# Block two's attention inputs reordered: query latents handled between key/value units, evictions shared by two engines

### What does this kernel compute?

```python
u_l, cq_l, ckv_l, kr_l = mixer_inputs(x * (1 + sc1) + sh1, w_in)     # one product, split in four
_, _, ckv_c, kr_c = mixer_inputs(ctx * (1 + sc1c) + sh1c, w_in)      # 256 context tokens
q = rms_norm(cq_l, q_norm_g) @ w_uq           # 384 -> 8 heads x (64 + 32 rope)
kv = rms_norm(ckv, kv_norm_g) @ w_ukv         # 256 -> 8 heads x (64 keys + 64 values), 768 tokens
p = softmax(q_nope @ k_nope.T + q_rope @ k_rope.T, scaled)
attn = p @ v
a, gte = split(u_l); conv = dwconv(a * sigmoid(gte), dw_w, dw_b)     # 31 taps, 512 channels
y = concat([silu(layer_norm(conv)), attn]) @ w_o + b_o
```

### What was edited?

The context's activation tiles are turned after convolution tiles 4 and 5 instead of before tiles 2 and 3, and scaled and split after the second gate. The key/value product waits for the query latents' squares only at its two context tiles. The query latents are evicted before the cast of the last key/value weight unit, normed alone, and turned after the second and third units of the key/value product; the query product follows the key/value product at once, in two halves around the key/value turns. ScalarE and VectorE each evict one of the two heads of a key pair. Rope of the queries is done in two halves of four heads, and the head turns stand half before and half after the value product. VectorE's taps are placed in other groups between the low parts. All four first units of the output projection (`wo2`) are cast and split directly ahead of attention. The arithmetic is the same.

```diff
# TensorE
 for f in range(2, 8):
-    if f < 4:
-        turn(t_c2, lambda k, t: Cx[:, t, k * P:(k + 1) * P], 4 * f - 4, 2, 4 * f - 8, 4)
-    else:
+    if f >= 4:
         pe.wait_ge(cv_v, f // 2 - 1)
     feature_tile(UNITS["conv_in"] + f, (UNITS["conv_in"] + f) % SLOTS, f % 4, XH, XL)
+    if f in (4, 5):
+        turn(t_c2, lambda k, t: Cx[:, t, k * P:(k + 1) * P], 4 * f - 12, 2, 4 * f - 16, 4)
 pe.wait_ge(t_c2.scaled, t_c2.base + KD)
 token_chunk(UNITS["q_in"], 4, XH, XL, n=QL)
+def q_turned(k):
+
+    if k == 0:
+        pe.wait_ge(lat_n, NT)
+    if k == 2:
+        pe.wait_ge(t_q2.scaled, t_q2.base + 1)
+    for t in range(NT):
+        m = pe.transpose(psum(q_bank[k])[:, t * P:(t + 1) * P], U[:, t, k * P:(k + 1) * P], ident[:, :])
+    m.then_inc(t_q2.turned, 1)
-pe.wait_ge(q_sq, NT)
-pe.wait_ge(t_c2.lo, t_c2.base + KD)
     for t in range(6):
+        if v == 0 and t >= NT:
+            pe.wait_ge(q_sq, t - NT + 1)
+            pe.wait_ge(t_c2.lo, t_c2.base + KD)
...
+    if v == 1:
+        q_turned(0)
+        q_turned(1)
+    if v == 2:
+        q_turned(2)
+
+pe.wait_ge(t_q2.lo, t_q2.base + 3)
+token_chunk(UNITS["uq"], (6, 7, 4, 5), QH, QLo, kt=3, n=QL, tile_ready=lambda t: pe.wait_ge(kv_sq, t) if t == 2 else None)
+pe.wait_ge(kv_sq, 6)
+token_chunk(UNITS["uq"] + 2, 0, QH, QLo, kt=3, n=QL, last=2)
 pe.wait_ge(lat_n, 10)
-pe.wait_ge(kv_sq, 6)
-turn(t_q2, lambda k, t: U[:, t, k * P:(k + 1) * P], 3)
-turn(t_k2, lambda k, t: U[:, t, QL + k * P:QL + (k + 1) * P], 2)
-turn(t_kc2, lambda k, t: U[:, t, 672 + k * P:672 + (k + 1) * P], 2, 2)
-pe.wait_ge(t_q2.lo, t_q2.base + 3)
-for c in range(2):
-    if c == 1:
-        pe.wait_ge(t_kc2.scaled, t_kc2.base + 2)
-    token_chunk(UNITS["uq"] + 2 * c, 4 * (1 - c), QH, QLo, kt=3, n=QL)
-
 pe.wait_ge(uq_copy, NT)
-pe.wait_ge(kr_rope, 1)
-for t in range(6):
-    src = U[:, t, 640:672] if t < NT else U[:, t - NT, 928:960]
-    m = pe.transpose(psum(6 + t // 4)[0:ROPE2, (t % 4) * P:(t % 4 + 1) * P], src, ident[:, :])
-m.then_inc(kr_turned, 1)
-
-pe.wait_ge(uq_copy, 2 * NT)
+turn(t_k2, lambda k, t: U[:, t, QL + k * P:QL + (k + 1) * P], 2, bank=4)
+turn(t_kc2, lambda k, t: U[:, t, 672 + k * P:672 + (k + 1) * P], 2, 2, bank=4)
+token_chunk(UNITS["uq"] + 2, 0, QH, QLo, kt=3, n=QL, first=2)
+
 pe.wait_ge(t_kc2.lo, t_kc2.base + 2)
 pe.wait_ge(unit_ready, UNITS["ukv"] + 1)
 s = UNITS["ukv"] % SLOTS
 for i in range(4):
     if i >= 2:
-        pe.wait_ge(kn_copy, 2 * (i - 1))
+        pe.wait_ge(kn_copy, i - 1)
...
+pe.wait_ge(uq_copy, 2 * NT)
+pe.wait_ge(kr_rope, 1)
+for t in range(6):
+    src = U[:, t, 640:672] if t < NT else U[:, t - NT, 928:960]
...
+def query_turned(hh):
+
+    pe.wait_ge(uq_rope, hh // 4 + 1)
+    for t in range(NT):
...
+    m.then_inc(q2_turned, 1)
+
+for hh in range(4):
+    if hh == 2:
+        pe.wait_ge(kn_copy, 3)
+        pe.wait_ge(uq_copy, 2 * NT + 3)
+    query_turned(hh)
+for t in range(6):
+    if t < NT:
+        pe.wait_ge(q2_copy, t + 1)
+    else:
+        pe.wait_ge(kn_copy, 4)
+        pe.wait_ge(uq_copy, 2 * NT + 4)
+    for k in range(2):
+        m = three(psum(2 + t), KH[:, k, t * P:(t + 1) * P], KL[:, k, t * P:(t + 1) * P],
...
+    if t < 5:
+        m.then_inc(kn_mm, 1)
+m.then_inc(unit_used, 1)
+for hh in range(4, HEADS):
+    pe.wait_ge(v2_copy, hh - 3)
+    query_turned(hh)
 pe.wait_ge(kr_copy, HEADS)
-pe.wait_ge(kn_copy, 8)
...
-pe.wait_ge(uq_rope, 1)
-for hh in range(HEADS):
-    b = 2 + hh % 2
-    if hh >= 2:
-        pe.wait_ge(q2_copy, hh - 1)
...
-    m.then_inc(q2_turned, 1)
-pe.wait_ge(q2_copy, HEADS)
-pe.wait_ge(v2_copy, 6)
+        if n == 1:
+            pe.wait_ge(q2_copy, 6)
+        if n == 2:
+            pe.wait_ge(q2_copy, HEADS)
+        if n == 3:
+            pe.wait_ge(v2_copy, 6)
...
# ScalarE
-scaled(t_c2, KD, lambda k: MC[:, 1, 8 + k:9 + k], lambda k: MC[:, 1, k:k + 1], n=CTX, bank=4)
-a.wait_ge(t_c2.lo, t_c2.base + KD)
...
 for i in range(4):
+    if i == 2:
+        a.wait_ge(cv_v, 2)
+        scaled(t_c2, KD, lambda k: MC[:, 1, 8 + k:9 + k], lambda k: MC[:, 1, k:k + 1], n=CTX, bank=4)
+        a.wait_ge(t_c2.lo, t_c2.base + KD)
     hi(UNITS["conv_in"] + 2 * i + 4, 2)
     a.wait_ge(unit_used, UNITS["conv_in"] + 2 * i + 2)
     if i >= 2:
         a.wait_ge(cv_v, i - 1)
     nc.scalar.activation(tmp[:, i % 2, :], psum((2 * i + 1) % 4), ACT.Sigmoid).then_inc(cv_sig, 1)
-hi(UNITS["kv_in"], 4)
+hi(UNITS["kv_in"], 1)
...
+hi(UNITS["kv_in"] + 2, 1)
 a.wait_ge(unit_used, UNITS["q_in"] + 4)
 for t in range(NT):
-    nc.scalar.copy(U[:, t, 0:QL], psum(4 + t)[:, 0:QL]).then_inc(q_copy, 1)
+    nc.scalar.copy(U[:, t, 0:QL], psum(4 + t)[:, 0:QL])
...
-hi(UNITS["uq"], 4)
+a.wait_ge(q_sq, NT)
+nc.scalar.activation(qs2[:, 1, 0:4], qs2[:, 0, 0:4], ACT.Sqrt, scale=1.0 / QL, bias=eps_ln[:, :]).then_inc(lat_rt, 1)
+hi(UNITS["kv_in"] + 3, 1)
+scaled(t_q2, 2, lambda k: qn_col[:, k:k + 1], banks=q_bank)
+hi(UNITS["uq"], 2)
+scaled(t_q2, 3, lambda k: qn_col[:, k:k + 1], banks=q_bank, first=2)
+hi(UNITS["uq"] + 2, 1)
 a.wait_ge(unit_used, UNITS["kv_in"] + 4)
...
 a.wait_ge(kv_sq, 6)
-nc.scalar.activation(qs2[:, 1, 0:4], qs2[:, 0, 0:4], ACT.Sqrt, scale=1.0 / QL, bias=eps_ln[:, :]).then_inc(lat_rt, 1)
-scaled(t_q2, 3, lambda k: qn_col[:, k:k + 1])
-scaled(t_k2, 2, lambda k: kvn_col[:, k:k + 1])
-scaled(t_kc2, 2, lambda k: kvn_col[:, k:k + 1], n=CTX)
-for c in range(2):
-    hi(UNITS["ukv"] + 2 * c, 2)
-    a.wait_ge(unit_used, UNITS["uq"] + 2 * c + 2)
-    for t in range(NT):
-        nc.scalar.copy(Qt[:, t, c * QL:(c + 1) * QL], psum(4 * (1 - c) + t)[:, 0:QL]).then_inc(uq_copy, 1)
+hi(UNITS["uq"] + 3, 1)
+a.wait_ge(unit_used, UNITS["uq"] + 2)
+for t in range(NT):
+    nc.scalar.copy(Qt[:, t, 0:QL], psum((6, 7, 4, 5)[t])[:, 0:QL]).then_inc(uq_copy, 1)
+hi(UNITS["ukv"], 1)
+scaled(t_k2, 2, lambda k: kvn_col[:, k:k + 1], bank=4)
+scaled(t_kc2, 2, lambda k: kvn_col[:, k:k + 1], n=CTX, bank=4)
+hi(UNITS["ukv"] + 1, 1)
+a.wait_ge(unit_used, UNITS["uq"] + 4)
+for t in range(NT):
+    nc.scalar.copy(Qt[:, t, QL:2 * QL], psum(t)[:, 0:QL]).then_inc(uq_copy, 1)
+for i in range(4):
+    if i < 3:
+        a.wait_ge(kn_mm, i + 1)
+    else:
+        a.wait_ge(unit_used, UNITS["ukv"] + 1)
+    src = PS[64:P, 4 + 2 * (i % 2):6 + 2 * (i % 2), :].rearrange("p b n -> p (b n)")[:, 0:KEYS]
+    nc.scalar.copy(K2[0:NOPE, 2 * i + 1, :], src).then_inc(uq_copy, 1)
...
-hi(UNITS["wo2"] + 2, 2)
-a.wait_ge(unit_used, UNITS["ukv"] + 2)
 for t in range(6):
-    nc.scalar.copy(V2[:, t, :], psum((4, 5, 6, 7, 0, 1)[t])).then_inc(v2_copy, 1)
+    if t < 5:
+        a.wait_ge(kn_mm, 4 + t)
+    else:
+        a.wait_ge(unit_used, UNITS["ukv"] + 2)
+    nc.scalar.copy(V2[:, t, :], psum(2 + t)).then_inc(v2_copy, 1)
+hi(UNITS["wo2"], 4)
...
# VectorE
 lo(UNITS["conv_in"] + 2, 2)
-split(t_c2, KD, lambda k: CH[:, k, :], lambda k: CL[:, k, :], n=CTX)
 for i in range(4):
+    if i == 2:
+        split(t_c2, KD, lambda k: CH[:, k, :], lambda k: CL[:, k, :], n=CTX)
...
-for n in range(EARLY):
-    for i in range(2):
-        tap(n, i)
-    if n % 5 == 4:
-        lo(UNITS["kv_in"] + n // 5)
-
-lo(UNITS["uq"], 4)
+
+def taps(first, last):
+
...
+def latent(x, n):
+
+    v.tensor_scalar(x, x, qs2[:, 2, n:n + 1], None, ALU.mult).then_inc(lat_n, 1)
+for j in range(4):
+    taps(3 * j, 3 * j + 3)
+    if j < 3:
+        lo(UNITS["kv_in"] + j)
+v.wait_ge(lat_rt, 1)
+step(v.reciprocal(qs2[:, 2, 0:4], qs2[:, 1, 0:4]))
+for t in range(NT):
+    latent(U[:, t, 0:QL], t)
+lo(UNITS["kv_in"] + 3)
+taps(12, 14)
+split(t_q2, 2, lambda k: QH[:, k, :], lambda k: QLo[:, k, :])
+lo(UNITS["uq"], 2)
+taps(14, 15)
+split(t_q2, 3, lambda k: QH[:, k, :], lambda k: QLo[:, k, :], first=2)
+lo(UNITS["uq"] + 2)
+taps(15, 18)
 v.wait_ge(lat_rt, 2)
...
+    latent(U[:, t, QL:QL + KVL] if t < NT else U[:, t - NT, 672:672 + KVL], 4 + t)
+lo(UNITS["uq"] + 3)
...
-split(t_q2, 3, lambda k: QH[:, k, :], lambda k: QLo[:, k, :])
+def query_rope(c):
+
+    v.wait_ge(uq_copy, NT * (c + 1))
+    qh = Qt[:, :, c * QL:(c + 1) * QL].rearrange("p t (h e) -> p t h e", e=QKD)
...
+    v.tensor_tensor(x2, r[2], r[3], ALU.add).then_inc(uq_rope, 1)
+v.wait_ge(kr_rope, 1)
+query_rope(0)
+lo(UNITS["ukv"])
 split(t_k2, 2, lambda k: KH[:, k, 0:SEQ], lambda k: KL[:, k, 0:SEQ])
 split(t_kc2, 2, lambda k: KH[:, k, SEQ:KEYS], lambda k: KL[:, k, SEQ:KEYS], n=CTX)
-
-lo(UNITS["ukv"], 4)
...
+lo(UNITS["ukv"] + 1)
+query_rope(1)
...
-    for e in range(2):
-        src = PS[64 * e:64 * e + 64, 2 * (i % 2):2 * (i % 2) + 2, :].rearrange("p b n -> p (b n)")[:, 0:KEYS]
-        v.tensor_copy(K2[0:NOPE, 2 * i + e, :], src).then_inc(kn_copy, 1)
+    src = PS[0:64, 4 + 2 * (i % 2):6 + 2 * (i % 2), :].rearrange("p b n -> p (b n)")[:, 0:KEYS]
+    v.tensor_copy(K2[0:NOPE, 2 * i, :], src).then_inc(kn_copy, 1)
-lo(UNITS["wo2"] + 2, 2)
 for hh in range(HEADS):
     v.wait_ge(q2_turned, hh + 1)
-    v.tensor_copy(Q2[:, hh, :], psum(2 + hh % 2)[0:QKD, :]).then_inc(q2_copy, 1)
```

(146 more changed lines are left out.)

### Where does the old version spend its time?

One profiled execution on the slowest core, in us unless ns is written; L12 is line 12 of the kernel. 1 busy time (PEld: TensorE's weight loads), 2 busy tenths in 40 slices (PEclk: granted clock), 3 DMA queues, 4 the chain that ended last, 5 costly groups with the idle time before them and its releaser, 6 DMA issues.

```text
span 2001.4 us, 25951 instructions
## 1 busy us (share of the span) xinstructions
PE 1838.2 (92%) x9518; PEld 1491.0 (74%) x9518; DVE 1306.0 (65%) x2472; ACT 775.5 (39%) x1249; POOL 38.4 (2%) x35
## 2 busy tenths in 40 slices
PE   7998989999999963999999999887799979999898
PEld 6775568888888833887887887677688758888786
DVE  4757846956876689236654774565685876667364
ACT  5236844432342353324412432424476353333211
POOL 0000000000000000000000000000043000000000
PEclk9999999999999986999999999988999979999999
DMA  6320003455554598224444774132100123232422
GB/s 198 105 95 11 1 15 99 135 156 152 164 170 140 167 208 183 74 96 136 148 147 140 251 228 133 46 103 74 53 1 33 43 74 96 93 105 87 165 95 74
DMA packets 99290, 225.02 MB, mean 112 GB/s; under 512 B 19168, under 2 KB 48480, under 8 KB 99184
## 3 DMA queue, kind: packets, MB, share of 16 engines
q1 hardware_dynamic: 52880, 165.76, 27.6%
q10 hardware_dynamic: 46304, 57.82, 9.4%
HBM read 202.68 MB, written 20.87 MB: 112 GB/s over the span
## 4 chain that ended last, share of the span: by engine, by line
PE 81%; DVE 11%; ACT 4%; issue 2%; ACTq 1%; DMA 0%; DVEq 0%; SPq 0%
PE PS L422 24%; PE PS L424 23%; PE PS L423 23%; PE PS L904 2%; PE PS L888 1%; DVE ST L1928 1%; PE PS L607 1%; PE PS L896 1%; DVE mx L1733 1%; PE PS L589 1%; DVE WL L1465 1%; DVE Sst L1932 1%; DVE Sst L1935 1%; PE PS L522 1%; PE PS L762 1%
## 5 line engine op out<-in xcount | busy, mean ns | idle before, releaser
L1465 DVE TENSOR_TENSOR WL<-raw,WH 128x1024 fp32r<-128x1024 f32 x228 | 277.5, 1222 | 348.5 <-ACT WH L988 339.0
L988 ACT CAST WH<-raw 128x1024 fp32r<-128x1024 f32 x228 | 237.5, 1046 | 586.7 <-PE PS L424 507.9
L422 PE MATMUL PS<-XH,WH 128*128 128x512 f32 x928 | 367.7, 396 | 6.8 <-DVE Vc L2008 4.5
L424 PE MATMUL PS<-XH,WL 128*128 128x512 f32 x928 | 363.6, 392 | 0.0
L423 PE MATMUL PS<-XL,WH 128*128 128x512 f32 x928 | 363.5, 392 | 0.0
L422 PE MATMUL PS<-WH,AH 128*128 128x512 f32 x688 | 271.0, 394 | 5.4 <-DVE AL L2188 5.4
L423 PE MATMUL PS<-WL,AH 128*128 128x512 f32 x688 | 269.0, 391 | 0.0
L424 PE MATMUL PS<-WH,AL 128*128 128x512 f32 x688 | 268.9, 391 | 0.0
L422 PE MATMUL PS<-WH,XH 128*128 128x512 f32 (+2 forms) x512 | 200.8, 392 | 33.6 <-DVE XL L1532 10.5
L422 PEld LDWEIGHTS PS<-XH,WH 128*128 128x128 f32 x928 | 175.5, 189 | 46.4 <-DVE Vc L2008 5.0
L424 PEld LDWEIGHTS PS<-XH,WL 128*128 128x128 f32 x928 | 175.4, 189 | 37.0
(11 more groups left out here) (349 smaller groups left out, 2508.9 us busy)
## 6 DMA issues: line engine op xcount, KB each, us to landing
raw<-units_dram SPq DMA_DIRECT2D x272, 512.0 KB, 3.4
ada_late<-ada_units_dram ACTq DMA_DIRECT2D x48, 512.0 KB, 4.0
wi_scratch<-WIe ACTq DMA_DIRECT2D x16, 512.0 KB, 2.9
ca_scratch<-CAr ACTq DMA_DIRECT2D x32, 256.0 KB, 3.5
WI<-wi_scratch SPq DMA_DIRECT2D x16, 512.0 KB, 8.0
CA<-ca_scratch SPq DMA_DIRECT2D x16, 512.0 KB, 5.0
Tm<-k_scratch SPq DMA_DIRECT2D x8, 512.0 KB, 21.2
bc<-bc_dram ACTq DMA_DIRECT2D x16, 160.0 KB, 2.2
```

The lines of the kernel that those rows point to most:

```text
L422: pe.matmul(o, lh, rh, start=start, stop=False)
L424: return pe.matmul(o, ll, rh, start=False, stop=stop)
L988: nc.scalar.copy(WH[:, (u + n) % SLOTS], raw[:, s]).then_inc(hi_done, 1)
L1465: v.tensor_tensor(WL[:, s], raw[:, (u + n) % 2], WH[:, s].bitcast(F32), ALU.subtract).then_inc(unit_ready, 1)
```

### How long did it take before?

| | before |
|---|---|
| time, median of 3 runs | 2003.71 us (2001.42 to 2008.1) |
| profiled execution, its own time | 2003.15 us |
| its span | 2001.4 us |
| TensorE busy | 1838.2 us (92%) |
| VectorE busy | 1306.0 us (65%) |
| ScalarE busy | 775.5 us (39%) |
| mean granted clock of TensorE | 0.962 |

### What was predicted before the run?

Block two's mixer was taken to wait more than it multiplies, with TensorE idle 30.7 of 98 us and little slack on VectorE. Terms -25 - 14 + 8 = -31 us gave 1972 us, between 1962 and 1986.

### What happened to the run time?

Change in run time: -1.6%.

The changed kernel takes 1971.86 us (median of 4 runs, 1970.44 to 1972.44) against 2003.99 us before (2001.42 to 2008.1): a ratio of 0.9837, with a 95% interval of 0.9819 to 0.9854. That is 32.1 us less.

A forecast was written before the change was run, and what follows sets the result against it.

The forecast's parts named there:

- three TensorE waits that go: Block two's mixer: waits of 10.2, 10.3 and 4.5 us are removed, 25.0 us in sum.
- copies, turns and the clock: Later in the stretch: split or overlapped copies and turns, and a clock not falling in shorter gaps, save another 14 us.
- given back ahead of attention: Output projection: four units cast and split ahead of attention, two through a raw buffer in series, cost about 8 us.
- The gated input: Gated convolution input, held back by the context tiles: moving them behind the first two gates saves 4.5 us.
- The start of the key/value product: Starting the key/value product without the query squares, which wait behind a ScalarE weight cast, saves 10.2 us.
- The norm of the query latents under the key/value product: Norming and turning query latents between the product's units, with the query product over the key/value norm, saves 10.3 us.
- VectorE's order could eat all the gains: VectorE's in-order taps and splits, with attention's longer serial start, eat all gains: near 2012 us; chance of slower 0.04.

### Why was the prediction right?

The prediction said 1972 us, from a sum of three TensorE waits that go (25.0 us), an estimate for copies, turns and the clock (14 us), and 8 us given back ahead of attention. The kernel took 1971.86 us. The main cause of the gain of 32.1 us is that TensorE no longer stands still ahead of the key/value product (10.2 us) and behind it (10.3 us): from the end of the query latents' product to attention's first row maximum, where its softmax starts, TensorE's idle time fell from 30.7 to 9.8 us, and its matmuls took 58.2 instead of 67.3 us because the granted clock rose from 0.84 to 0.98. These 30 us are most of the 37.5 us by which the whole stretch from block two's first turns shrank.

The mechanism was right in direction in every term that was tried, but the agreement to 0.1 us is luck: the terms with a run of their own came out 1.3 to 2.3 us beside the forecast, some to one side and some to the other, and this cancels.

- **The gated input, forecast at 4.5 us.** TensorE waited for the convolution's gated input, held back by the turning of the context tiles. With the context tiles moved behind the first gates, and three small transfers with them, the kernel before gained 6.8 us. The term was too small: behind the 4.5 us wait the granted clock was 0.51 for the next matmuls, which the sum had not charged to this term. Its cause was told in part: 2.4 us of the chain that held the gate back were ScalarE issuing three transfers, which the prediction does not name and no run moves alone.
- **The start of the key/value product, forecast at 10.2 us.** The prediction put this down to one thing, the product no longer waiting for the query squares behind a weight cast. This step was incomplete. With that alone, the kernel before gained 2.6 us; TensorE then waited for the low parts of the weights, which VectorE makes between its convolution taps, and longer for the norms behind the product (14.3 us instead of 10.3). With VectorE's convolution taps in groups of six instead of ten as well, it gained 12.5 us. And the changed kernel with all 40 early taps put back in groups of ten ahead of the query norm lost 9.5 us. So the early start was worth little without VectorE's new order; the prediction named that order only as a danger. What the order gives by itself was not run.
- **The norm of the query latents under the key/value product, forecast at 10.3 us.** With both norms made together again the changed kernel lost 8.9 us, and waits of 7.7 and 2.4 us came back; in the one traced execution the stretch grew by 13.3 us. Mechanism and size were right within this spread.
- **What is given back ahead of attention, forecast at 8 us.** It is there: TensorE waits 9.8 us at the first scores while two weight units go through load, cast and split in series. With the first two units cast right behind the key copies and split between the head copies, the wait was 3.0 us and the changed kernel gained 9.3 us, to 1962.56 us; the traces place 6.0 us of this ahead of the first row maximum.
- **Copies, turns and the clock, estimated at 14 us.** No run has this alone. The four measured terms come to -6.8 - 12.5 - 8.9 + 9.3 = -18.9 us, which leaves 13.2 us of the 32.1 to it, if the terms add. Since the clock also stands in the measured terms, this number is no proof of the estimate. What the traces show: in the kernel before, TensorE waited for VectorE's key copies (K), for its copies of the turned heads (Q) and for ScalarE's copies of the query product (Qt), 9.7 us in all, and the changed kernel has none of these waits.

```profile
PE PS L422 <- DVE K L2075: 4.3, 2, 2.2
...
PE PS L878 <- DVE Q L2080: 2.5, 2, 2.3
PE PS L422 <- ACT Qt L1369: 2.1, 1, 2.1
...
PE PS L888 <- DVE Q L2080: 0.8, 1, 0.8
```

Whether the sharing of the key copies between two engines did it was not tried.

The forecast that VectorE's order could eat all the gains did not come true, but the run with taps in groups of ten shows how near it lies: the same work in another order costs 9.5 us.

### What carries over to other kernels?

A wait is released by an instruction, but that instruction stands in an engine's ordered list: before a wait is counted as gain, follow the list of every engine that feeds the next step, here VectorE's convolution taps between the weights' low parts, and ask what paces it once the wait is gone. Ask of each TensorE wait of several us also how many matmuls behind it ran at the lower clock. Look at what else an engine's list holds in front of the step that is waited for: here three small transfers stood there for 2.4 us. Where weights go through two buffers, cast them as early as the engines' lists allow, and not as a group ahead of the next stage: here the third unit's load waited for the first one's split, and moving two of four units earlier gained 9.3 us.

### What did the runs show of the hardware?

In the kernel before, TensorE waited 4.5 us for the gated input, and behind this wait the granted clock was 0.51: matmuls of 512 columns started 0.43 us apart from 1301.8 until 1307.9 us, about 6 us, and moving what held the gate back gained 6.8 us. What such a wait costs behind it is not fixed: in the run with the early start and taps in groups of six, TensorE waited 4.4 us at the same place, and the lower level lasted for 2.8 us (granted clock 0.50 from 1300.2 to 1303, 0.98 from there to 1306). The Trainium skill, page "TensorE: Matmul & The Clock Gate", section "HAM oscillation — how this bites in real kernels", describes a matmul kernel whose transfers make the engine wait between bursts, so that the clock falls again for every burst, and advises to reorder the loop so that the engine stays at the high clock; the rise of the granted clock from 0.84 to 0.98 in the changed stretch agrees. Ahead of the changed code, the profiled executions already differ by up to 5.3 us (first turns of block two at 1265.8 to 1271.1 us), so that single traces of this kernel are better compared by stretch than by the clock time of one event.
